# Cross attention on the sample cache: products on four column quarters, interleaved with the prompt's chunks

**Profiler page.** The page is one execution under the profiler, slowest core; times in us unless marked ns, Lnnn a source line. Parts: engine busy times, 40 slices in busy tenths (PEclk is TensorE's granted clock), DMA queues, the critical chain, the costliest instruction groups (busy, mean ns, idle before and its releaser), DMA issues. The chain is left out here.

```text
span 2357.1 us, 32363 instructions
## 1 busy us (share of the span) xinstructions
PE 2105.9 (89%) x14156; PEld 1947.8 (83%) x14156; DVE 943.4 (40%) x1301; ACT 626.9 (27%) x845; POOL 725.8 (31%) x356
## 2 busy tenths in 40 slices
PE   6999857699899999999899995867989999999995
PEld 5999646599579999999789974756975899999995
DVE  4544588433214330232273367763421143203313
ACT  4312631132213221222251135211331132212211
POOL 3333212233013334343243332122320233343431
PEclk9999879799999999999899996777999999999997
DMA  5432101332352222222353220022325322222221
GB/s 215 143 111 82 46 0 55 112 108 90 121 174 72 82 88 83 89 81 81 115 179 101 91 73 18 1 88 97 108 72 190 122 72 83 83 95 81 81 90 50
DMA packets 61237, 219.51 MB, mean 93 GB/s; under 512 B 10612, under 2 KB 11288, under 8 KB 58792
## 3 DMA queue, kind: packets, MB, share of 16 engines
q1 hardware_dynamic: 60216, 214.32, 26.8%
q10 hardware_dynamic: 880, 3.11, 0.3%
HBM read 202.47 MB, written 11.40 MB: 91 GB/s over the span
## 5 line engine op out<-in xcount | busy, mean ns | idle before, releaser
L892 POOL TENSOR_TENSOR WL<-RAW,WH 128x1024 fp32r<-128x1024 f32 (+1 forms) x276 | 644.3, 2335 | 1307.3 <-ACT WH L928 1307.3
L528 PE MATMUL PS<-XH,WH 128*128 128x288 f32 x2880 | 623.0, 298 | 18.7 <-DVE XL L1201 10.9
L528 PE MATMUL PS<-XH,WL 128*128 128x288 f32 x2880 | 619.5, 297 | 0.0
L528 PE MATMUL PS<-XL,WH 128*128 128x288 f32 x2880 | 618.8, 297 | 0.0
L928 ACT ACTIVATE WH<-RAW 128x1024 fp32r<-128x1024 f32 x276 | 292.6, 1061 | 1104.6 <-PE PS L528 1093.2
L528 PEld LDWEIGHTS PS<-XH,WH 128*128 128x128 f32 x2880 | 467.2, 190 | 22.8 <-issue 15.9
L528 PEld LDWEIGHTS PS<-XH,WL 128*128 128x128 f32 x2880 | 466.8, 190 | 0.0
L528 PEld LDWEIGHTS PS<-XL,WH 128*128 128x128 f32 x2880 | 466.8, 190 | 0.0
L528 PE MATMUL PS<-HH,WH 128*128 128x288 f32 x704 | 151.1, 296 | 3.6 <-DVE FT L1806 3.6
L528 PE MATMUL PS<-HH,WL 128*128 128x288 f32 x704 | 150.8, 296 | 0.0
L528 PE MATMUL PS<-HL,WH 128*128 128x288 f32 x704 | 150.6, 296 | 0.0
(11 more groups left out here) (260 smaller groups left out, 2395.3 us busy)
## 6 DMA issues: line engine op xcount, KB each, us to landing
RAW<-in_w_gu SPq DMA_DIRECT2D x88, 512.0 KB, 3.2
RAW<-in_w_dn SPq DMA_DIRECT2D x48, 512.0 KB, 3.2
RAW<-in_w_in SPq DMA_DIRECT2D x44, 512.0 KB, 3.3
KV<-in_cache_k SPq DMA_DIRECT2D x32, 512.0 KB, 4.6
KV<-in_cache_v SPq DMA_DIRECT2D x32, 512.0 KB, 4.5
RAW<-in_w_xk SPq DMA_DIRECT2D x16, 512.0 KB, 4.8
RAW<-in_w_xv SPq DMA_DIRECT2D x16, 512.0 KB, 3.2
RAW<-in_w_v SPq DMA_DIRECT2D x16, 512.0 KB, 3.3
```

The costliest lines, as they stand in the source:

```text
L528: return nc.tensor.matmul(out, lhsT=lhsT, rhs=rhs, start=start, stop=stop)
L892: nc.gpsimd.tensor_tensor(WL[:, s, w], RAW[:, r, w], WH[:, s, w].bitcast(f32), ALU.subtract).then_inc(split_done.sem, 1)
```

**Timings so far.**

| | before |
|---|---|
| median of 3 runs | 2369.06 us (2368.94 to 2370.35) |
| profiled execution, its own time | 2358.93 us |
| profiled execution, span | 2357.1 us |
| TensorE busy | 2105.9 us, 89% of the span |
| VectorE busy | 943.4 us, 40% |
| GpSimd busy | 725.8 us, 31% |
| ScalarE busy | 626.9 us, 27% |
| mean granted TensorE clock | 0.945 |
| cache pieces loaded | 32 of keys and 32 of values, 512 KB each, 4.6 and 4.5 us from issue to landing |

**Task.**

```python
def cross_attn(xn, mk, mv, w_xq, w_xo):   # X_HEADS = 4, X_HD = 256, N_MEM = 256, D_MODEL = 1024
    B, T, _ = xn.shape
    q = (xn @ w_xq).reshape(B, T, X_HEADS, X_HD)
    s = jnp.einsum('bthd,bmhd->bhtm', q, mk).astype(jnp.float32) * (X_HD ** -0.5)
    p = jax.nn.softmax(s, axis=-1).astype(xn.dtype)
    o = jnp.einsum('bhtm,bmhd->bthd', p, mv).reshape(B, T, X_HEADS * X_HD)
    return o @ w_xo

def layer(x, pos, mem_k, mem_v, state, lw):
    ...
    mix, new_state = mixing(rmsnorm(x, g_mix), pos, state, w_in, w_ga2, ...)
    x = x + mix
    x = x + cross_attn(rmsnorm(x, g_xattn), mem_k, mem_v, w_xq, w_xo)
    x = x + swiglu(rmsnorm(x, g_ffn), w_gate, w_up, w_down)
    return x, new_state

for l in range(DEPTH):
    ...
    hp, new_p = layer(hp, pos_p, mk, mv, init_p, lw)                              # prompt
    hs, new_s = layer(hs, pos_s, cache_mem_k[l], cache_mem_v[l], init_s, lw)      # samples
```

**Change tried.** The 32 cache pieces now go through 14 buffers. Ten of them are filled during the "out" projection, before its last three weight units are loaded; the others are loaded when the query projection has ended. The sample products use weight tiles of 32 columns, one for each sequence: four sequences go to the four column quarters of the array, and write to four partition quarters of one PSUM bank. The number of matmuls stays 256 in a layer, of 256 columns each. Scores, softmax, transposes and values of the samples are placed between those of the prompt's chunks; the prompt keeps banks 0 to 3, the samples get 4 to 7. The samples' division by the softmax sum moves from the probabilities to the results. The zero fill of the query tile moves from VectorE to GpSimd. The softmax work on the samples is done on 128 partitions, head by head.

```diff
@@ -46,7 +46,9 @@
-KV_SLOTS = 4
+KV_AT = (0, 1, 2, 3, 4, 5, 6, 7, 8, 9, 0, 1, 2, 3, 4, 5,
+         6, 7, 8, 9, 10, 11, 12, 13, 4, 5, 6, 7, 8, 9, 10, 11)
+KV_SLOTS = 14
@@ -173,8 +175,8 @@
-        PX = place("PX", [128, 2, 4, NMEM], r_g)
-        PT = place("PT", [128, 2, 4, SEQ], r_v)
+        PX = place("PX", [128, 2, 4, NMEM], r_xl)
+        PT = place("PT", [128, 2, 4, SEQ], r_g)
@@ -201,11 +203,13 @@
-        SS = place("SS", [64, 4, 256], r_e)
+        SS = place("SS", [128, 4, 2, NMEM], r_e)
-        QZ = [place("QZ0", [128, 33 * 64], r_mix), place("QZ1", [128, 33 * 64], r_kk)]
-        KV = [place("KV0", [128, 1024], r_g + 8192), place("KV1", [128, 1024], r_g + 12288),
-              place("KV2", [128, 1024], r_v + 16384), place("KV3", [128, 1024], r_e + 4096)]
+        QZ = place("QZ", [128, KB, DEC_B, 32], r_mix)
+        PTS = place("PTS", [128, 4, 4, 128], r_kk)
+        KV = [place(f"KV{i}", [128, 1024], at) for i, at in enumerate(
+            [r_g + 4096 * i for i in range(4)] + [r_v + 4096 * i for i in range(5)] + [r_mix + 8192]
+            + [r_xh + 4096 * i for i in range(4)])]
@@ -496,21 +500,31 @@
                 sp.dma_start(o["s_st"][l, :, 3:6], SC[:, :, :, :]).then_inc(sc_stored.sem, 16)
                 sp.wait_ge(st_done.sem, st_done.at(l, 15))
                 sp.dma_start(o["s_stm"][l], SCM[:, :, :, :]).then_inc(sc_stored.sem, 16)
-                units("out", "w_out", 3, 8)
-                units("xq", "w_xq", 0, 3)
-
+                def cache(start, stop):
+                    for n in range(start, stop):
+                        earlier = [k for k in range(n) if KV_AT[k] == KV_AT[n]]
+                        if earlier:
+                            sp.wait_ge(kv_used.sem, kv_used.at(l, earlier[-1] // 4 + 1))
+                        part = 2 * (n % 8) + n // 8 % 2
+                        src = t["cache_k"][l, part] if n < 16 else t["cache_v"][l, part]
+                        sp.dma_start(KV[KV_AT[n]][:, :], src).then_inc(kv_loaded[KV_AT[n]].sem, 16)
+
+                sp.wait_ge(gated.sem, gated.at(l, len(STEPS)))
+                cache(4, 10)
+                units("out", "w_out", 3, 5)
+                sp.wait_ge(ol_ready.sem, ol_ready.at(l, 8))
+                cache(0, 4)
                 sp.wait_ge(kout_stored.sem, kout_stored.at(l, 16))
                 sp.wait_ge(vout_stored.sem, vout_stored.at(l, 16))
-                sp.wait_ge(ol_ready.sem, ol_ready.at(l, 8))
                 sp.dma_start(KMEM[:, :, :], o["mem_k"][l]).then_inc(kmem_loaded.sem, 16)
                 sp.dma_start(VMEM[:, :, :], o["mem_v"][l]).then_inc(kmem_loaded.sem, 16)
-                units("xq", "w_xq", 3, 8)
+                units("out", "w_out", 5, 8)
+                units("xq", "w_xq", 0, 8)
                 units("xo", "w_xo", 0, 3)
-                for n in range(32):
-                    sp.wait_ge(kv_used.sem, kv_used.at(l, n - KV_SLOTS + 1))
-                    piece = 2 * (n % 8) + n // 8 % 2
-                    src = t["cache_k"][l, piece] if n < 16 else t["cache_v"][l, piece]
-                    sp.dma_start(KV[n % KV_SLOTS][:, :], src).then_inc(kv_loaded[n % KV_SLOTS].sem, 16)
+                sp.wait_ge(unit_done.sem, unit_done.at(l, U0["xq"] + 8))
+                cache(20, 24)
+                cache(10, 20)
+                cache(24, 32)
                 units("xo", "w_xo", 3, 8)
                 for f in range(2):
                     units(f"gu{f}", "w_gu", 0, 2 * FG, f)
@@ TensorE @@
+                def piece(n):
+                    slot = KV_AT[n]
+                    uses = KV_AT[:n + 1].count(slot)
+                    pe.wait_ge(kv_loaded[slot].sem, kv_loaded[slot].at(l, 16 * uses))
+                    return KV[slot]
+                def sample_scores(hh):
+                    pe.wait_ge(qz_ready.sem, qz_ready.at(l, hh + 1))
+                    if hh == 1:
+                        pe.wait_ge(rs_ready.sem, rs_ready.at(l, 2))
+                    for st in range(2):
+                        kv = [piece(8 * hh + 4 * st + b) for b in range(4)]
+                        for h2 in range(2):
+                            for d in range(2):
+                                at = 512 * h2 + NMEM * d
+                                for b in range(4):
+                                    last = mm(bank(4 + 2 * hh + h2, NMEM * st, NMEM)[32 * b:32 * b + 32],
+                                              QZ[:, 4 * hh + 2 * h2 + d, 4 * st + b, :], kv[b][:, at:at + NMEM], d == 0, d == 1)
+                        last.then_inc(kv_used.sem, 1)
+                def sample_transposes(h):
+                    pe.wait_ge(xexp_ready.sem, xexp_ready.at(l, h + 1))
+                    for st in range(2):
+                        for m in range(2):
+                            last = nc.tensor.transpose(bank(4 + h, 128 * (2 * st + m), 128),
+                                                       SS[:, h, st, 128 * m:128 * m + 128], IDENT[:, :])
+                    last.then_inc(xp_done.sem, 1)
+                def sample_values(hh, st):
+                    pe.wait_ge(xpt_ready.sem, xpt_ready.at(l, 2 * hh + 2))
+                    kv = [piece(16 + 8 * hh + 4 * st + b) for b in range(4)]
+                    for h2 in range(2):
+                        for m in range(2):
+                            at = 512 * m + 256 * h2
+                            for b in range(4):
+                                last = mm(bank(4 + 2 * hh + h2, 256 * st, 256)[32 * b:32 * b + 32],
+                                          PTS[:, 2 * hh + h2, 2 * st + m, 32 * b:32 * b + 32], kv[b][:, at:at + 256],
+                                          m == 0, m == 1)
+                    last.then_inc(kv_used.sem, 1)
+                def sample_back(h):
+                    pe.wait_ge(xs_out.sem, xs_out.at(l, h + 1))
+                    for d in range(2):
+                        for st in range(2):
+                            last = nc.tensor.transpose(bank(4 + h, 128 * (2 * d + st), 128),
+                                                       SS[:, h, st, 128 * d:128 * d + 128], IDENT[:, :])
+                    last.then_inc(xt_done.sem, 1)
                 def prompt_scores(tc):
                     if tc >= 2:
-                        pe.wait_ge(p_exp.sem, p_exp.at(l, tc - 1))
...
-                prompt_scores(0)
-                for tc in range(NC):
-                    if tc + 1 < NC:
-                        prompt_scores(tc + 1)
+                def prompt_transposes(tc):
                     pe.wait_ge(pn_ready.sem, pn_ready.at(l, tc + 1))
-                    if tc >= 2:
-                        pe.wait_ge(pt_ready.sem, pt_ready.at(l, tc - 1))
                     for h in range(4):
                         for m in range(2):
-                            last = nc.tensor.transpose(bank(4 + 2 * (tc % 2) + m, 128 * h, 128),
+                            last = nc.tensor.transpose(bank(2 * (tc % 2) + m, 128 * h, 128),
                                                        PX[:, tc % 2, h, 128 * m:128 * m + 128], IDENT[:, :])
                     last.then_inc(pt_done.sem, 1)
+                def prompt_values(b):
+                    if b >= 4:
+                        pe.wait_ge(al_ready.sem, al_ready.at(l, b - 3))
+                    for m in range(2):
+                        last = mm(bank(b % 4), VMEM[:, m, 128 * b:128 * b + 128], PT[:, m, b // 2, :], m == 0, m == 1)
+                    last.then_inc(pv_done.sem, 1)
+                features("xq", 1, 8, XH, XL)
+                pe.wait_ge(gemm_evac.sem, gemm_evac.at(l, B0["xq"] + 8))
+                pe.wait_ge(kmem_loaded.sem, kmem_loaded.at(l, 32))
+                prompt_scores(0)
+                sample_scores(0)
+                prompt_scores(1)
+                sample_scores(1)
+                prompt_transposes(0)
+                sample_transposes(0)
+                sample_transposes(1)
+                sample_transposes(2)
+                sample_transposes(3)
+                sample_values(0, 0)
+                prompt_scores(2)
+                prompt_transposes(1)
+                sample_values(0, 1)
+                prompt_scores(3)
+                prompt_transposes(2)
+                sample_values(1, 0)
+                prompt_transposes(3)
+                sample_values(1, 1)
                 pe.wait_ge(pt_ready.sem, pt_ready.at(l, NC))
-                for b in range(8):
-                    for m in range(2):
-                        last = mm(bank(b), VMEM[:, m, 128 * b:128 * b + 128], PT[:, m, b // 2, :], m == 0, m == 1)
-                    last.then_inc(pv_done.sem, 1)
-                pe.wait_ge(al_ready.sem, al_ready.at(l, 8))
-                pe.wait_ge(qz_ready.sem, qz_ready.at(l, 2))
-                def sample_products(n):
-                    hh, b = n // 8 % 2, n % 8
-                    pe.wait_ge(kv_loaded[n % KV_SLOTS].sem, kv_loaded[n % KV_SLOTS].at(l, 16 * (n // KV_SLOTS + 1)))
-                    kv = KV[n % KV_SLOTS]
```

(248 more changed lines are left out.)

3 lines of the change are left out of this document (removed).

**Outcome.** The edit saved 3.5% of the run time.

The kernel after takes 2282.51 us (median of 4 runs, 2280.84 to 2284.21) against 2369.0 us before (median of 4 runs, 2353.84 to 2370.35): a ratio of 0.9649, with a 95% interval of 0.9609 to 0.9689. The saving is 86.5 us.

What follows compares the result with a forecast made beforehand. TensorE alone was taken to set the attention stage's pace: 58 us of work plus 5 us and 0 to 4 us of waits, 63 to 67 us instead of 106.9, saving 86 us in both layers: 2280 us, range 2258 to 2312 us.

Steps and rivals of the forecast that it cites:

- The products: Samples' 256 matmuls in a layer's attention: 55.7 us before, four side by side 14 us, nearer 20 with weight loads; 17 taken.
- The prompt's work and the transposes: Attention stage: prompt keeps about 36 us (scores 14.3, values 16.5, transposes some 5); samples' wider transposes add about 5 us.
- The wait for loads: Second half of the samples' scores waits for twenty-two pieces loaded after the projection, 1.5 us each: 5 us allowed.
- The other waits: Waiting elsewhere in the attention stage, with samples partly filling the softmax chain's holes between prompt chunks: 0 to 4 us.
- The sum: Attention stage per layer: 58 us of TensorE work plus waits, 63 to 67 us instead of 106.9.
- The work: TensorE's own work in a layer's attention stage, sample matmuls, prompt and transposes together: 58 us.
- The last step: From stage to whole kernel: some 43 us saved a layer, 86 us in both, 2369 us to about 2280 us.
- The strongest way to slower: Sample matmuls: quarters do not overlap, each drains at 0.38 us; 97 us, stage some 143 us, 2441 us; slower chance 0.03.

Runs made afterwards that it cites:

- the five experiments: Against the kernel after: neighbours on same quarter 2303.03 us; samples' transposes/values moved 2296.12; no second key loads 2267.2; early pieces late 2298.66; every sequence one quarter 2331.95.

**Why the prediction was right.**

The kernel went from 2369.0 to 2282.5 us. The main cause is that four column quarters of the array multiply side by side. The samples' 256 matmuls of a layer took 55.7 us before, 0.217 us apart, and take 18.3 us now, with four beginning in each 0.217 us. With all sequences put on one quarter, and the rest of the change kept, the matmuls went back to 0.218 us apiece and the attention stage from 62.8 us (mean of the layers) to 92.1 us. So the overlap is worth 29.3 us a layer, 59 us of the 88.2 us that the two stages lost. The products themselves became 38 us shorter (56.4 to 18.3 us), but with quick products some 8 us of waits came into view that the slow ones had hidden. The other 14.8 us a layer are nearly all waiting that the rest of the change took away: TensorE was idle for 13.5 us of the stage before, and for 0.4 us with all sequences on one quarter. How the order of the work, the early loads and the smaller moves (the division, the zero fill, the softmax on 128 partitions) share in that was not tested.

- **The products.** The prediction took 17 us a layer, from 14 us for a perfect overlap and a guess that weight loads would raise it. Measured: 18.3 us. The guess named the wrong reason. Where nothing waits, the overlap is fourfold (64 products in 3.59 us); what was lost was lost to the lower clock in two batches of 32, which took 3.48 and 3.41 us in place of 1.93, at granted clocks of 0.53 and 0.54. The evidence, 512-column products on quarters 0.23 us apart in the mixing block against 0.52 us for full-width ones, pointed the right way, but showed less than was taken from it: a factor of about two, on quarters of half the rows and half the columns, and the 0.52 us came from a stretch at a clock of 0.84. That four column quarters would overlap fourfold was an assumption, and it came true. The Trainium skill, TensorEngine Tiling (Array Packing), section Key Properties, says that different tiles can load weights and multiply in parallel. The traces agree: four products begin in 0.217 us on four quarters, and one on one quarter.
- **The prompt's work and the transposes** were put at 41 us together and took less, 35.7 us in layer 0 (54.0 us busy, less 18.3 of products). Of the difference 2.2 us are in the prompt's values, 14.3 us (7.30 + 7.03) for a forecast of 16.5, which was read from a stretch of the kernel before at a granted clock of 0.84:

```profile
602.86:619.40 16.54, 16.54 (x32) 6.93 (x32) 4.84 (x7) 4.18 (x7) 0.00 (x0) 0.84 0.01 1
```

- **The wait for loads.** The prediction allowed 5 us for the second half of the scores. The wait itself was 3.8 us in layer 0 and 4.8 us in layer 1, but with six second loads of key pieces left out, which removes this wait, the stage was 7.7 us a layer shorter, because the clock then stayed full throughout (1.00 in place of 0.95 and 0.92). The term was sized by the wait alone and left out the slow matmuls that followed it.
- **The other waits.** Allowed were 0 to 4 us; 4.4 us came in layer 0 (0.17 + 0.25 + 1.72 + 2.22), all for the softmax. Before, the 27.0 us of the prompt's chunks held 8.4 us of idle time (18.65 us busy), so about half of it was filled, as forecast. That the samples' transposes and values filled it is not shown: with these moved behind the prompt's chunks, and ScalarE's and VectorE's work to match, the softmax waits were still 4.2 us, and the stage was 7.1 us longer a layer because the last value pieces now came late (6.8 us of waits for them in layer 0, 5.7 us in layer 1).
- **The sum.** 63 to 67 us were forecast for the stage, and 62.1 and 63.5 us came; 2280 us were forecast, and 2282.5 us came. The work was put too high (58 us, measured 54.0 and 54.7) and the waits came at the upper end of what was allowed (5 to 9 us, measured 8.1 and 8.8), so that errors of up to 5 us in single terms partly cancelled. The last step leant the same way: 63 to 67 us a layer give 2281 to 2289 us, and 2280 was stated. That the time came within 2.5 us is therefore partly luck; the mechanism and the size of the main term were right.
- **The strongest way to slower**, quarters that do not overlap and drain one after the other at 0.38 us, did not occur. Even with every product on one quarter the spacing was 0.218 us, and that kernel, at 2331.95 us, was still 1.5% below before.

The early loads matter for a second-order reason. Once the products are quick, the cache pieces are the next limit: while those that load after the projection came in, the DMA engines were busy for 0.91 of the first 21 us, at 348 GB/s:

```profile
585.00:606.00 21.00, 16.47 (x161) 10.79 (x162) 6.75 (x13) 8.13 (x26) 2.35 (x1) 0.92 0.91 348
```

With the ten early pieces loaded late as well the stage took 72.4 us in place of 62.8, and the kernel 2298.66 us.

That the profiled spans differ by 75 us and the medians by 86.5 us fits with the clock of layer 0's mixing block, 1.00 in the one profile and 0.70 in the other. The change is not what lowers it: with the four products of a sequence placed next to each other on one quarter, which leaves everything ahead of the stage as in the kernel after, that window had a clock of 0.97 and the stage began at 574.27 us, as in the kernel before (574.35 us). That execution took 2276.66 us, and the other three of the same kernel 2301.80 to 2304.38 us. Whether the lower clock there comes more often with the change, and what brings it about, is not shown.

**What to carry to other kernels.**

Products that use a quarter of the array's columns can run four at a time, if neighbours in the queue go to different quarters; the same products in another loop order gave back 8.7 us of 29 us a layer (the products alone 17.5 of 38 us), and on one quarter all of it. When a stage becomes so much shorter, look at once at what feeds it: here loads that had been hidden set waits, and the longer ones were mostly paid twice, by their length and by matmuls at the lower clock behind them. Fill the waits with other work, and load ahead of the stage what the buffers can hold.

**What the runs showed of the hardware that was not expected.**

With the four products of a sequence on one quarter and then the four of the next, 64 products took 8.09 us, 0.126 us apiece. If each quarter took one product at a time and all began strictly in order, four products would need three steps of 0.217 us, 0.163 us apiece; with a single quarter, in the same loop order, they needed 0.218 us each. The single starts in the trace say the same: on one quarter they stand 0.216 us apart; with the neighbours on one quarter, four quarters in use, they come for the most part in pairs 0.03 us apart, one pair about every 0.22 us. So two quarters seem to be served at a time, and a product for another quarter to begin ahead of one that stands before it in the queue. The trace does not name the quarter of a start, and how far ahead one can begin these runs do not show.

The granted clock in the same stretch of layer 0's mixing block (360 to 400 us) was 1.00 in the profile of before, 0.70 after, and 0.97, 0.70, 0.59, 0.73 and 0.71 in the five experiments, in the order above. The attention stage began between 574.3 and 588.7 us accordingly. An effect of less than some 10 us in this kernel is better read from the stage than from the time.
